# Transposed activations passed in beside the plain ones, the norm's row scale put on after the products, and two identity products in place of four at the end of the expert loop

## The chip, the cores and the metric

The kernel runs on one core of one Trainium2 chip. The metric is the time of the whole kernel on the device in microseconds, the median of several executions. One more execution was taken with the hardware profiler; all rows below are from it.

## The reference, cut to what matters

One decoder layer in float32 for 256 tokens of width 1024. The first half mixes tokens; the second half is a mixture of 32 experts of which each token takes 4.

```python
def rms_norm(x, g):
    y = xf * lax.rsqrt(jnp.mean(xf * xf, axis=-1, keepdims=True) + EPS)
    return (y * g.astype(jnp.float32)).astype(x.dtype)

def hybrid_mixer(x, mem, ...):
    h = rms_norm(x, g_mix)
    rq, rk, rv, rg, mq, mk, mv, cq, gl = jnp.split(h @ w_in, SPLIT_POINTS, axis=-1)
    ... retention(rq, rk, rv), moba_attention(rms_norm(mq), rms_norm(mk), mv)
    mk_, mv_ = jnp.split(rms_norm(mem, g_mem) @ w_mem_kv, 2, axis=-1)
    qc, kc = rms_norm(cq), rms_norm(mk_)          # cross-attention into mem
    gates = jax.nn.sigmoid(gl + b_gate)
    y = gates[0] * (o_ret @ w_br_ret) + gates[1] * (o_moba @ w_br_moba) + gates[2] * (o_mem @ w_br_mem)
    return x + y @ w_out

def moe_ffn(x, ...):   # top 4 of 32 experts: act(xt @ w_mlp1[e] + b1) @ w_mlp2[e] + b2, weighted, added to x
```

Since the row factor r = rsqrt(mean(x*x) + eps) is one number per token, (r * x * g) @ w equals r * ((x * g) @ w). Where a second norm follows per head (mq, mk, cq, ck), r falls out but for its epsilon, which becomes eps / (r * r).

## The kernel before, in words

The program is written by hand: each engine has its own instruction stream, and semaphores join them.

**Mixer.** `GROUPS` lists 23 products of 512 output columns. Each has one or two weight tiles ("units", 1 MB each, 512 rows x 512 columns). SyncE's queue loads them into a ring of four buffers `raw`; unit m waits until unit m-4 is used (`unit_used`). The activations stand as the stationary operand, transposed, in `hTf` (a view of the tile `PTs`). The first group, `rqk`, uses plain float32 products (two records each in the trace, L1180). All later groups split both operands: ScalarE makes a high part of the weights (`mix_hi`, function `mix_high`, L589), VectorE the rest (`rest`, function `mix_low`, L788), likewise `hTh` and `hTl` of the activations (and `mTh`, `mTl` for `mem`), and TensorE adds three products high x high, high x rest, low x high (L1184 to L1186). There are two buffers `mix_hi`, so the high part of unit m waits until unit m-2 is used.

The function `schedule()` writes out one list of steps, `STEPS`, that TensorE, ScalarE and VectorE all walk in that order: `split` (high and low part of a unit), `group` (the products and what takes them from PSUM), `task` (a block of transposes or an attention product). Groups come in the order rqk, mq, mk, cq, ck, cv, rv, mv, rg, gates, branches, out. A group's PSUM pair is one of two, taken in turn. Before `rqk`, x is squared and summed by row on ScalarE, a root and a reciprocal follow, VectorE scales the rows (`row_norm`, L775) into `hx`, TensorE transposes them (L1201, task `hT`), and VectorE takes them from PSUM times the gain into `hTf` (L880). The same is done with `mem` in the second set of `hT` tasks between `rqk` and `mq`. The groups rv, cv, mv and rg are copied from PSUM to `V` by ScalarE (L627); the gates by VectorE with the bias added (L831).

**Experts.** An "item" is one expert with up to 64 of its tokens. Each needs 12 tiles of 1 MB: eight `up` tiles (L1359) and four `down` tiles (L1365). They go through a ring of 17 slots on SyncE's queue (`merge_raw`, `gate_raw`, `prob_raw`, `raw`, `hi_raw`, `low_raw`, `mT` are names of slots); a slot's first load waits for the mixer to leave it, each later one until the tile in it is used. TensorE does the `up` of item j, then the `down` of item j-1, whose rows Y are then spread over the tokens by a product with a 0/1 matrix (scatter) and added to X by VectorE (L1035).

The last item is written out apart, after the loop: `up` (L1359), four transposes (L1452), X put into four PSUM banks by products with an identity (L1457), `down` of the item before with transposes in the middle (L1386), the scatter of that item's rows (L1466), `down` of the last item, and its scatter (L1479), all in the same four banks. ScalarE and VectorE copy the banks out (L754, L1127), and four stores follow. The last `down` tile is loaded as two halves of 512 KB (L520).

## Time and profile before

| what | value |
|---|---|
| median of three executions | 1252.67 us (1249.5 to 1253.37) |
| the profiled execution | 1252.45 us, span 1250.6 us |
| TensorE matmul busy | 1167.3 us, 93% |
| VectorE / ScalarE busy | 408.6 us / 224.2 us |
| moved by DMA | 452.85 MB, mean 362 GB/s |
| items | 32 (the products of L1359, the copies XG and the units hT each come to 32 items) |

The span runs from the first to the last instruction; the profiled execution's own time is 1.85 us more. The mixer takes about the first quarter, where DMA engines are half busy and TensorE is full; the experts take the rest, where both are near full, so neither busy share says alone which of them sets the time.

### The profile page before, as it was taken

To read this page: it belongs to the slowest core of one execution; us is meant where nothing else is said; L and a number is where in the kernel's file an instruction comes from. 1 tells how busy PE (TensorE), PEld (TensorE's weight loads), DVE (VectorE), ACT (ScalarE), POOL (GpSimd) and SP (SyncE) were. 2 spreads that over 40 slices of the span, in tenths; PEclk is the share of its full clock that TensorE was granted. 3 is DMA by queue.
4 is the path that set the end of the run, shared out by engine and by line. 5 is a ranking of instruction groups with operands and counts; after the bars stand their busy time and mean duration, and the time that the engine had idled before them with its cause. 6 is when DMAs were issued, how large, how long until landed. Compare 5 with 4: busy or idle time off the path is not lost.

```text
span 1250.6 us, 13535 instructions
## 1 busy us (share of the span) xinstructions
PE 1167.3 (93%) x5428; PEld 532.4 (43%) x5428; DVE 408.6 (33%) x679; ACT 224.2 (18%) x336; POOL 8.7 (1%) x17
## 2 busy tenths in 40 slices
PE   6999999999999999999999999899999998999997
PEld 3887777877333333333333333233333332332332
DVE  4665665764232322222222222222222222222221
ACT  3344446442011100100000110000000000000001
POOL 0100000000000000000000000000000000000000
PEclk9999999999999999999999999999999999999999
DMA  7654444579999999999999999999999999999996
GB/s 281 206 177 160 143 151 144 189 288 418 386 418 417 417 417 417 417 417 417 417 417 417 417 418 417 417 418 417 417 417 418 416 417 418 417 417 417 417 417 259
DMA packets 95460, 452.85 MB, mean 362 GB/s; under 512 B 7312, under 2 KB 7344, under 8 KB 62576
## 3 DMA queue, kind: packets, MB, share of 16 engines
q1 hardware_dynamic: 93664, 447.25, 89.0%
q10 hardware_dynamic: 960, 2.44, 0.6%
q0 software_dynamic: 784, 2.38, 0.6%
q8 instruction: 43, 0.70, 0.2%
q14 instruction: 9, 0.07, 0.0%
HBM read 450.99 MB, written 1.05 MB: 361 GB/s over the span
## 4 chain that ended last, share of the span: by engine, by line
PE 52%; DMA 41%; DVE 2%; ACT 2%; SPq 1%; issue 1%; ACTq 0%; DVEq 0%
PE PS L1359 13%; DMA merge_raw<-in_w_mlp 11%; DMA raw<-in_w_mlp 9%; PE PS L1365 9%; DMA gate_raw<-in_w_mlp 7%; DMA hi_raw<-in_w_mlp 7%; PE PS L1184 5%; PE PS L1185 5%; PE PS L1186 5%; PE PS L1395 4%; DMA prob_raw<-in_w_mlp 2%; DMA low_raw<-in_w_mlp 2%; DMA mT<-in_w_mlp 2%; PE PS L1337 1%; PE PS L1201 1%; PE PS L1180 1%
## 5 line engine op out<-in xcount | busy, mean ns | idle before, releaser
L1359 PE MATMUL PS<-merge_raw,XG 128*64 128x512 f32 x640 | 145.9, 597 | 8.0 <-DMA merge_raw<-in_w_mlp 7.5
L1100 DVE TENSOR_SCALAR hT<-PS 128x512 f32<-128x512 f32 x32 | 22.1, 691 | 380.7 <-PE PS L1359 380.7
L728 ACT ACTIVATE hT<-hT 128x512 f32<-128x512 f32 x31 | 19.5, 631 | 566.1 <-DVE hT L1100 566.1
L1359 PE MATMUL PS<-raw,XG 128*64 128x512 f32 x464 | 106.4, 597 | 6.3 <-DMA raw<-in_w_mlp 6.1
L788 DVE TENSOR_TENSOR rest<-raw,mix_hi 128x2048 fp32r<-128x2048 f32 x38 | 86.9, 2290 | 57.8 <-ACT mix_hi L589 57.7
L1028 DVE COPY XG<-PS 128x512 f32<-128x512 f32 x32 | 22.1, 691 | 240.1 <-PE PS L1344 240.1
L1184 PE MATMUL PS<-mix_hi,hTh 128*128 128x512 f32 x224 | 89.9, 401 | 3.1 <-DVE hTl L956 1.6
L1035 DVE TENSOR_TENSOR X<-X,PS 128x512 f32<-128x512 f32 x120 | 74.4, 681 | 51.9 <-PE PS L1395 51.9
L1185 PE MATMUL PS<-rest,hTh 128*128 128x512 f32 x224 | 89.2, 398 | 0.0
L1359 PEld LDWEIGHTS PS<-merge_raw,XG 128*64 128x64 f32 x640 | 43.1, 136 | 106.4 <-issue 78.4
L1186 PE MATMUL PS<-mix_hi,hTl 128*128 128x512 f32 x224 | 87.4, 390 | 0.0
L589 ACT ACTIVATE mix_hi<-raw 128x2048 fp32r<-128x2048 f32 x38 | 72.6, 1913 | 52.8 <-PE PS L1186 51.8
L1359 PE MATMUL PS<-hi_raw,XG 128*64 128x512 f32 x328 | 75.2, 597 | 3.9 <-DMA hi_raw<-in_w_mlp 3.8
L1365 PE MATMUL PS<-merge_raw,AT 128*64 128x512 f32 x280 | 64.6, 596 | 8.5 <-DMA merge_raw<-in_w_mlp 8.5
L1365 PE MATMUL PS<-raw,AT 128*64 128x512 f32 x256 | 59.4, 597 | 6.8 <-DMA raw<-in_w_mlp 6.8
L1359 PE MATMUL PS<-gate_raw,XG 128*64 128x512 f32 x264 | 61.2, 597 | 4.9 <-DMA gate_raw<-in_w_mlp 4.7
L1359 PEld LDWEIGHTS PS<-raw,XG 128*64 128x64 f32 x464 | 31.1, 136 | 78.6 <-issue 57.3
L1337 PE MATMUL PS<-hx,SG 128*64 128x512 f32 x256 | 60.4, 592 | 0.0
L714 ACT ACTIVATE Y<-PS 128x512 f32<-128x512 f32 x31 | 18.6, 599 | 230.3 <-PE PS L1365 230.3
L1395 PE MATMUL PS<-Y,ST 64*128 64x512 f32 x240 | 59.6, 615 | 0.0
L1184 PEld LDWEIGHTS PS<-mix_hi,hTh 128*128 128x128 f32 x224 | 41.9, 187 | 15.3 <-issue 2.8
L1365 PE MATMUL PS<-hi_raw,AT 128*64 128x512 f32 x176 | 40.9, 597 | 6.0 <-DMA hi_raw<-in_w_mlp 6.0
(274 smaller groups left out, 1225.2 us busy)
## 6 DMA issues: line engine op xcount, KB each, us to landing
merge_raw<-in_w_mlp SPq DMA_DIRECT2D x115, 1024.0 KB, 21.9
raw<-in_w_mlp SPq DMA_DIRECT2D x91, 1024.0 KB, 22.1
hi_raw<-in_w_mlp SPq DMA_DIRECT2D x65, 1024.0 KB, 22.1
gate_raw<-in_w_mlp SPq DMA_DIRECT2D x46, 1024.0 KB, 22.0
raw<-in_w_in SPq DMA_DIRECT2D x26, 1024.0 KB, 5.0
prob_raw<-in_w_mlp SPq DMA_DIRECT2D x23, 1024.0 KB, 22.1
mT<-in_w_mlp SPq DMA_DIRECT2D x22, 1024.0 KB, 21.7
low_raw<-in_w_mlp SPq DMA_DIRECT2D x21, 1024.0 KB, 21.9
```

The source lines that it names most:

```text
L589: act.activation(mix_high_part(m)[:, :], raw[m % MIX_RING][:, :], ACT.Copy).then_inc(wh_done, 1)
L788: dve.tensor_tensor(rest[m % MIX_RING][:, :], raw[m % MIX_RING][:, :], mix_high_part(m)[:, :].bitcast(F32), ALU.subtract)\
L1028: dve.tensor_copy(XG[:, :, :].rearrange("p (h c) s -> p h c s", h=2), banks[4].rearrange("p (c h s) -> p h c s", h=2, s=SL)).then_inc(xg, 1)
L1035: dve.tensor_tensor(X[:, t, 512 * n:512 * n + 512], X[:, t, 512 * n:512 * n + 512], scatter_bank(t, n), ALU.add)\
L1100: dve.tensor_scalar(glu, PS[:, 0:1024:2], LIMIT, None, ALU.min).then_inc(swi, 1)
L1184: pe.matmul(pair[gi_ % 2][:, t, :], parts[0][:, k, rows], wh, start=(k == 0), stop=False)
L1185: pe.matmul(pair[gi_ % 2][:, t, :], parts[0][:, k, rows], wl, start=False, stop=False)
L1186: mm = pe.matmul(pair[gi_ % 2][:, t, :], parts[1][:, k, rows], wh, start=False, stop=(k == kc - 1))
L1337: mm = pe.matmul(banks[3][n * SL:(n + 1) * SL, :], SG[:, t, :], hx[:, t, n * 512:(n + 1) * 512], start=(t == 0), stop=(t == 1))
L1359: mm = pe.matmul(PS[h * SL:(h + 1) * SL, n * 512:(n + 1) * 512], XG[:, u, :], tile[:, h * D + n * 512:h * D + (n + 1) * 512], start=False, ...
L1365: mm = pe.matmul(out[n * SL:(n + 1) * SL, :], parts[:, 2 * v + c, :], tile[:, c * D + n * 512:c * D + (n + 1) * 512], start=(v == 0 and c ...
L1395: pe.matmul(scatter_bank(t, n), ST[rows, t * P:(t + 1) * P], Y[rows, :], start=True, stop=True).then_inc(sc_pe, 1)
```

## The change

x and mem are also passed transposed (`xT`, `memT`, 1 MB each, made on the host). The mixer's `hTf` is now gain times `xT`, without the row scale. The row scale r is worked out later and put on where a product leaves PSUM: on `tq` for rqk, on `V`, on the gates. For the four normed groups the epsilon of the root is scaled instead (`eps2`). The 32 transposes of x and mem and what takes them from PSUM go. x itself is still loaded (it is the residual and gives r), and mem too (for its r). Eight products on a zeroed tile stand at TensorE's start. At the end, X goes through the identity only for the two banks that ScalarE copies out, placed inside `up`; for the other two VectorE adds X at the end. The scatter of item j-1 moves from ahead of the last `down` into its middle.

```diff
-    between = {"rqk": tasks(*[("hT", 1, t, kk) for t in tiles for kk in range(2)]),
+    between = {"rqk": [],
-    steps = tasks(*[("hT", 0, t, kk) for t in tiles for kk in range(2)])
+    steps = []
...
+        xT = hx[:, :, :].rearrange("p t (k s) -> p (t k) s", s=S)
+        memT = gates[:, 0, D:3 * D].rearrange("p (k s) -> p k s", s=S)
+        warm_tile = tq[1][:, 0, 0:P]
...
+                if m == 0:
+                    sp.dma_start(xT[:, 0:4, :], a["xT"][:, 0:4, :]).then_inc(xT_in[0], 16)
+                    sp.dma_start(w[:, 0:2, :], mixer_source(g, hk)[:, 0:2, :]).then_inc(first_half, 16)
+                    sp.dma_start(w[:, 2:4, :], mixer_source(g, hk)[:, 2:4, :]).then_inc(raw_in[0], 16)
+                    sp.dma_start(xT[:, 4:8, :], a["xT"][:, 4:8, :]).then_inc(xT_in[1], 16)
+                if m == 2:
+                    for t in range(TT):
+                        sp.dma_start(X[:, t, :], a["x"][0, t * P:(t + 1) * P, :]).then_inc(x_half[t], 16)
+                if m == 3:
+                    sp.dma_start(memT, a["memT"]).then_inc(memT_in, 16)
...
+            def head_roots(name, heads, n):
+                i, e = NORMS.index(name), TT * (name == "ck")
+                act.wait_ge(eps2_done, 1 + (name == "ck"))
+                for t in range(TT):
+                    cols = slice(16 * i + t * heads, 16 * i + (t + 1) * heads)
+                    ins = act.activation(stat[:, 1, cols], stat[:, 0, cols], ACT.Sqrt, bias=eps2[:, e + t:e + t + 1], scale=1.0 / n)
+                ins.then_inc(sd_done, 1)
...
+                    if g == "mq":
+                        act.wait_ge(mem_in, 16)
+                        row_squares("mem", mem)
+                    if g == "mk":
+                        act.wait_ge(hTf_done, 3)
+                        act.activation(mTh[:, :, :], hTf, ACT.Copy).then_inc(hTh_done, 1)
...
-                        act.activation(V[g][:, :, :], P2, ACT.Copy).then_inc(pair_sem(g), 1)
+                        for t in range(TT):
+                            ins = act.activation(V[g][:, t, :], P2[:, t, :], ACT.Copy,
+                                                 scale=stat[:, 2, 16 * norm + t:16 * norm + t + 1])
...
+            def with_gain(src, k0, k1, c):
+                dve.tensor_tensor(hTf[:, k0:k1, :], src[:, k0:k1, :],
+                                  gcol[:, c + k0:c + k1].rearrange("p (c o) -> p c o", o=1).to_broadcast([P, k1 - k0, S]),
+                                  ALU.mult).then_inc(hTf_done, 1)
...
+                    if g == "mk":
+                        dve.wait_ge(hTh_done, 2)
+                        dve.tensor_tensor(mTl[:, :, :], hTf, mTh[:, :, :].bitcast(F32), ALU.subtract).then_inc(hTl_done, 1)
...
-                            ins = dve.tensor_tensor(gates[:, t, 512 * i:512 * i + 512], P2[:, t, :], bg[:, i % 2, :], ALU.add)
+                            ins = dve.scalar_tensor_tensor(gates[:, t, 512 * i:512 * i + 512], P2[:, t, :], rx[:, t:t + 1], bg[:, i % 2, :],
+                                                           ALU.mult, ALU.add)
...
-                dve.tensor_copy(X[:, t, 512:D], banks[LAST_BANK[t, 1]]).then_inc(end_dve, 1)
+                dve.tensor_tensor(X[:, t, 512:D], X[:, t, 512:D], banks[LAST_BANK[t, 1]], ALU.add).then_inc(end_dve, 1)
...
+            pe.wait_ge(warm, 2)
+            for _ in range(8):
+                pe.matmul(banks[7][:, 0:P], warm_tile, warm_tile, start=True, stop=True)
...
             for u in range(W1U):
                 up(j, u)
-            pe.wait_ge(sc_add, 4 * (j - 1))
+                if u == 3:
+                    pe.wait_ge(sc_add, 4 * (j - 1))
+                    pe.wait_ge(at, j)
+                if u in (3, 5):
+                    t = (u - 3) // 2
+                    pe.matmul(banks[LAST_BANK[t, 0]], ident, X[:, t, 0:512], start=True, stop=False)
...
-            for t, n in quarters:
-                pe.matmul(banks[LAST_BANK[t, n]], ident, X[:, t, n * 512:(n + 1) * 512], start=True, stop=False)
...
-            pe.wait_ge(yc, j)
-            pe.wait_ge(st_act, j)
-            for t, n in quarters:
-                rows = slice(n * SL, (n + 1) * SL)
-                pe.matmul(banks[LAST_BANK[t, n]], STL[rows, t * P:(t + 1) * P], Y[rows, :], start=False, stop=False)
             pe.wait_ge(at, j + 1)
             for v in range(W2U):
                 tile, landed, count = last_down_tile(v)
+                if v == 2:
+                    pe.wait_ge(yc, j)
+                    pe.wait_ge(st_act, j)
+                    for t, n in quarters:
+                        rows = slice(n * SL, (n + 1) * SL)
+                        pe.matmul(banks[LAST_BANK[t, n]], STL[rows, t * P:(t + 1) * P], Y[rows, :], start=(n == 1), stop=False)
```

How the change moves instructions is shown at three places. First, SyncE's queue from its start. `X` is x, `hx` holds `xT` after the change, `gates` holds `memT`, and `raw0` to `raw3` are the ring. Before:

```order
L422 DMA X<-in_x 128x1024 x2
L439 DMA raw0<-in_w_in 128x4x512
L439 DMA raw1<-in_w_in 128x4x512
L442 DMA mem<-in_mem 128x2x1024
L439 DMA raw2<-in_w_in 128x4x512
L439 DMA raw3<-in_w_in 128x4x512
L439 DMA raw0<-in_w_in 128x4x512 [waits unit_used]
```

and after the change:

```order
L446 DMA hx<-in_xT 128x1024
L447 DMA raw<-in_w_in 128x2x512
L448 DMA raw<-in_w_in 128x2x512
L449 DMA hx<-in_xT 128x1024
L451 DMA raw<-in_w_in 128x4x512 x2
L454 DMA X<-in_x 128x1024 x2
L451 DMA raw<-in_w_in 128x4x512
L456 DMA gates<-in_memT 128x2048
L457 DMA mem<-in_mem 128x2x1024
L451 DMA raw<-in_w_in 128x4x512 [waits unit_used] x4
```

x has moved behind three units, and both copies of mem stand ahead of the fifth unit (the first that reuses a ring buffer).

Second, ScalarE from the high part of unit 2 (the first of group mq) to the roots of mq. L589 (L615 after) is `mix_high`, L572 (L598) the row squares of mem, L618 (L645) the high part of mem. Before:

```order
L589 ACTIVATE mix_hi0<-raw2 128x2048 [waits raw_in2]
L589 ACTIVATE mix_hi1<-raw3 128x2048 [waits raw_in3]
L618 ACTIVATE hTh<-PTs 128x2048 [waits bank_read2,bank_read3,bank_read1,bank_read0]
L589 ACTIVATE mix_hi0<-raw0 128x2048 [waits unit_used,raw_in0]
L589 ACTIVATE mix_hi1<-raw1 128x2048 [waits unit_used,raw_in1]
L618 ACTIVATE mTh<-PTs 128x2048 [waits bank_read2,bank_read3,bank_read1,bank_read0]
L622 ACTIVATE gates<-PS 128x1024 [waits sq_done,unit_used]
L563 ACTIVATE stat<-stat,misc 128x16 [waits ss_done,sq_done]
```

and after:

```order
L615 ACTIVATE mix_hi0<-raw0 128x2048 [waits unit_used,raw_in0]
L615 ACTIVATE mix_hi1<-raw1 128x2048 [waits unit_used,raw_in1]
L598 ACTIVATE gates,stat<-mem 128x1024 [waits sq_done,mem_in]
L598 ACTIVATE gates,stat<-mem 128x1024 [waits sq_done]
L578 ACTIVATE stat<-stat,misc 128x2 [waits sq_done]
L649 ACTIVATE gates<-PS 128x1024 [waits sq_done,unit_used]
L589 ACTIVATE stat<-stat,eps2 128x8 [waits eps2_done,ss_done,sq_done]
L589 ACTIVATE stat<-stat,eps2 128x8
L615 ACTIVATE mix_hi0<-raw2 128x2048 [waits unit_used,raw_in2]
L615 ACTIVATE mix_hi1<-raw3 128x2048 [waits unit_used,raw_in3]
L645 ACTIVATE mTh<-PTs 128x2048 [waits hTf_done]
```

The row squares of mem now stand in group mq, and mem's high part is one group later, behind the high parts of the two cq units (mem's low part on VectorE likewise).

Third, TensorE at the last item. L1359 (L1404 after) is `up`, L1365 (L1410) `down`, L1466 (L1517) the scatter of the item before. Before:

```order
L1359 MATMUL PS<-gate_raw,XG 64x512 x8
L1452 MATMUL PS<-misc,SS 128x128 x2
L1452 MATMUL PS<-misc,b_and_alibi 128x128 x2
L1457 MATMUL PS<-X,misc 128x512 x4
L1365 MATMUL PS<-prob_raw,AT 64x512 x4
L1365 MATMUL PS<-raw,AT 64x512 x4
L1386 MATMUL PS<-misc,hT 128x128 x4
L1365 MATMUL PS<-raw,AT 64x512 x8
L1466 MATMUL PS<-Y,b_and_alibi 128x512 x4
L1365 MATMUL PS<-raw,b_and_alibi 64x512 x4
L1365 MATMUL PS<-hi_raw,b_and_alibi 64x512 x12
L1479 MATMUL PS<-b_and_alibi 128x512 x4
```

and after:

```order
L1404 MATMUL PS<-merge_raw,XG 64x512 x12
L1498 MATMUL PS<-X,misc 128x512
L1404 MATMUL PS<-merge_raw,XG 64x512 x8
L1498 MATMUL PS<-X,misc 128x512
L1404 MATMUL PS<-gate_raw,XG 64x512 x8
...
L1410 MATMUL PS<-raw,AT 64x512 x8
L1410 MATMUL PS<-raw,b_and_alibi 64x512 x4
L1410 MATMUL PS<-hi_raw,b_and_alibi 64x512 x4
L1517 MATMUL PS<-Y,b_and_alibi 128x512 x4
L1410 MATMUL PS<-hi_raw,b_and_alibi 64x512 x8
L1527 MATMUL PS<-b_and_alibi 128x512 x4
```

Two identity products remain, inside `up`, and the first two `down` tiles of the last item now stand ahead of the scatter of the item before.

## Rows read from the trace of the kernel before

**Rows 1.** Windows: busy us (records) by engine, granted clock, DMA share, GB/s

```profile
200.00:250.00 50.00, 48.22 (x241) 39.90 (x240) 36.27 (x36) 29.37 (x32) 2.87 (x3) 1.00 0.50 160
600.00:1000.00 400.00, 366.63 (x1672) 122.80 (x1670) 94.05 (x191) 35.06 (x65) 0.00 (x0) 1.00 1.02 417
1239.00:1240.00 1.00, 1.00 (x6) 0.29 (x4) 0.00 (x0) 0.00 (x0) 0.00 (x0) 1.00 0.16 66
```

**Rows 2.** Chain that ended last: start us, us, what

```profile
540.60 24.36 DMA hi_raw<-in_w_mlp
...
1195.53 24.62 DMA gate_raw<-in_w_mlp
...
1222.73 3.44 PE PS L1457 x8
...
1233.96 0.61 ACT Y L714
...
1236.60 7.04 PE PS L1365 x32
```

**Rows 3.** Timeline of TensorE: start us, us, what [idle before <-releaser]

```profile
9.39 3.65 PE L1201 MATMUL PS<-misc,hx 128*128 128x128 f32 x16 [9.39 <-DVE hx L775]
14.02 15.85 PE L1180 MATMUL PS<-raw,PTs 128*128 128x512 f32 x32 [0.98 <-DVE PTs L880]
...
31.38 0.47 PE L1184 MATMUL PS<-mix_hi,hTh 128*128 128x512 f32 x1
...
43.46 0.48 PE L1184 MATMUL PS<-mix_hi,hTh 128*128 128x512 f32 x1
...
56.54 0.50 PE L1184 MATMUL PS<-mix_hi,hTh 128*128 128x512 f32 x1
...
67.84 1.04 PE L1201 MATMUL PS<-misc,tq 128*128 128x128 f32 x8
...
104.80 0.46 PE L1229 MATMUL PS<-V_rv,PTs 128*128 128x128 f32 x2 [1.16 <-issue]
```

**Rows 4.** Timeline of TensorE's weight loads within L1180

```profile
17.57 0.32 PEld L1180 LDWEIGHTS PS<-raw,PTs 128*128 128x128 f32 x1 [0.52 <-issue]
18.12 0.19 PEld L1180 LDWEIGHTS PS<-raw,PTs 128*128 128x128 f32 x1 [0.24 <-issue]
```

**Rows 5.** Timeline of ScalarE at the start, with the loads it waited for

```profile
5.28 1.06 ACT L597 ACTIVATE gates<-X 128x1024 f32<-128x1024 f32 x1 [2.12 <-DMA X<-in_x]
...
6.72 1.06 ACT L597 ACTIVATE gates<-X 128x1024 f32<-128x1024 f32 x1 [0.29 <-DMA X<-in_x]
...
14.71 1.06 ACT L572 ACTIVATE gates<-mem 128x1024 f32<-128x1024 f32 x1 [6.45 <-DMA mem<-in_mem]
...
20.11 1.91 ACT L589 ACTIVATE mix_hi<-raw 128x2048 fp32r<-128x2048 f32 x1 [0.26 <-DMA raw<-in_w_in]
```

**Rows 6.** Groups of 9 to 300 us, by form: mean ns of one

```profile
L788 DVE TENSOR_TENSOR rest<-raw,mix_hi 128x2048 fp32r<-128x2048 f32 x38 | 86.9, 2290 | 57.8 <-ACT mix_hi L589 57.7
L822 DVE TENSOR_TENSOR tq<-PS,stat 128x1024 f32<-128x1024 f32 x4 | 4.9, 1224 | 0.1
L618 ACT ACTIVATE hTh<-PTs 128x2048 fp32r<-128x2048 f32 x1 | 1.9, 1896 | 0.0
L666 ACT ACTIVATE oT_ret<-PS,gains 128x512 fp32r<-128x512 f32 x2 | 1.2, 667 | 0.0
L627 ACT ACTIVATE V_rv<-PS 128x1024 f32<-128x1024 f32 x1 | 1.0, 1023 | 3.6 <-PE PS L1186 3.6
```

**Rows 7.** Timeline of VectorE: low part of the first ck unit

```profile
64.45 2.29 DVE L788 TENSOR_TENSOR rest<-raw,mix_hi 128x2048 fp32r<-128x2048 f32 x1
```

**Rows 8.** Timeline of SyncE's queue, the last loads

```profile
1216.25 6.10 SPq L480 DMA_DIRECT2D hi_raw<-in_w_mlp  x2
1222.53 3.47 SPq L520 DMA_DIRECT2D hi_raw<-in_w_mlp  x2
```

**Rows 9.** Tile hi_raw, 1205 to 1251 us: four loads, the last two halves

```profile
DMA to landing us min/median/max: 15.5/17.9/21.1
```

More of the change, by code:

```diff
@@ L873, in _ @@
                 blocks = b.rearrange("p (c s) -> p c s", s=P)
[L874 to L883 removed]
+                if kind == "qT":
                     g, t = key[1:]
@@ L1501 @@
         del arrays[n]
+    for n in ("x", "mem"):
+        arrays[n + "T"] = np.ascontiguousarray(arrays[n][0].T.reshape(KC, P, S).transpose(1, 0, 2))
     arrays["decay"], arrays["alibi"], arrays["misc"] = host_constants()
```

118 lines of the change are left out of this document (59 added, 59 removed).

## The prediction

> **What bounds the kernel now.** I read the windows first, to see which resource is full in which stage. In the mixer TensorE is full (48.22 of 50 us) and the DMA engines are half idle (0.50): transfers wait for ring buffers that TensorE frees. In the expert loop the DMA engines are full (1.02, 417 GB/s) and TensorE has gaps (366.63 of 400 us) [rows 1]. The chain of waits says the same: up to about 540 us it runs on TensorE, then through weight transfers of 22 to 24 us each up to the last item, and from 1222.73 us on TensorE again, but for the copies of Y [rows 2]. The timeline of the start shows what there is to win: TensorE begins at 9.39 us with transposes, then rqk at 14.02, mq at 31.38, mk at 43.46 [rows 3]; before that the chain is load x, square, root, scale.
>
> A time saved on TensorE in the mixer reaches the end: the first expert loads wait for the mixer's last steps, and from there transfers run without a stop, so the whole stream starts earlier. A time saved after the last `up` counts only as far as the last tiles have landed.
>
> **The start, loads.** A fit of the landings [rows 5]: x's halves are there at 5.28 and 6.72 (1.39 MB issued by then, misc among it), mem at 14.71 (4.54 MB), unit 3 at 20.11 (6.63 MB). So landing = 3.2 us + MB / 0.40, within 0.4 us. Put on the new order: xT first half 5.3, unit 0 in halves 6.7 and 8.0, xT second half 9.3, unit 1 11.9, unit 2 14.5, x 17.1 and 19.8 (1 MB of decay and alibi tables, issued on ScalarE's queue after `hTh`, joins in), unit 3 22.4, memT 25.0, mem 27.7, unit 4 30.3.
>
> Here a rule speaks against the change. The rows give two loads of 512 KB landing 1.44 us apart [rows 5], the full rate, so halves cost nothing in my sum. The Trainium skill ("DMA: Bandwidth & Descriptors", section "Bandwidth") asks for loads of at least 1 MB for good efficiency and has 78% there, less below. By an estimate from that page of 1.9 us per half, the four halves would put everything behind them about 2 us later, unit 4 at 32.4 and the gain 2 us lower. Here the row decides.
>
> **The start, engines.** VectorE's gain product on half of xT: half of a 128x2048 tensor_tensor, 2.29/2 = 1.15 us [rows 6], so `hTf` is half ready at 6.5 and all at 10.5. rqk begins at 6.75, 7.3 us before its place now. Its 32 records are now 0.84 us apart (0.32 + 0.52) until 18, then 0.43 (0.19 + 0.24) [rows 4]: a factor of two, TensorE's levels of 1.2 and 2.4 GHz. About 4.6 records fell in the slow stretch, 4 us. With the same again rqk takes 15.7 us: done at 22.5. The low part of unit 2 (landed 14.5, high 1.9, low 2.3: 18.8) is ready. So mq starts at 22.5 instead of 31.38: 7.3 from the start and 1.6 from mem's 16 transposes that stood between. `mq` takes its 12.1 us with the rqk transposes behind it (31.38 to 43.46) [rows 3]: mk could start at 34.6. mk needs unit 4: landed 30.3, high part 1.9, low part 2.3 [rows 6] gives 34.6 too, since VectorE is free at about 30.8 (after low part of unit 3 at 26.7, tq 1.4 in two pieces, the gain product on memT 2.3). Both sides come out the same, which makes **mk at 34.65, a gain of 8.8 us**, robust: were TensorE faster, unit 4 would hold it.
>
> **After that.** ScalarE gets mem's squares (2.4 us) and root into group mq, VectorE loses mTl there; I carried both forward. The normed tq of mq is done at 42.8, qT of rqk at 44, the low part of unit 6 at 46.3, cq starts at 47.75 (56.54 less 8.8) [rows 3]. In group mk, ScalarE now has mTh (1.9) ahead of its square, and VectorE mTl (2.3) ahead of the reduce: square done 50.55, mTl 52.4, reduce 53.5, roots 54.1, tq 55.65, qT of mq 56.9, ret_s 57.8, low part of unit 8 at 60.1. Now that low part ends at 66.74 [rows 7] and ck can begin after the transposes at 68.9 [rows 3]: 2.1 us to spare. In the new program ck wants it at 60.05: **0.1 us lost**, spare used up. Behind ck nothing is added, VectorE waits for TensorE again.
>
> V copies: one of 128x1024 takes 1.02; two of 128x512 with a scale from memory, by the nearest row 0.667 each [rows 6], 1.2 to 1.33 together. TensorE waits for that copy at 104.80 [rows 3], and after rg ScalarE goes straight into work that a low part waits for; cv and mv have slack. **0.2 twice, 0.4 lost** (0 to 0.7). The gate products read the same PSUM and write the same tile: 0. The second root per group, 0.3 us, lies in slack. Start and mixer together: 8.8 - 0.1 - 0.4 = **8.3 us**.
>
> Bounds. Worse: the clock. From the first transpose at 9.39 to the rise at 18 were 8.6 us [rows 3, 4]; if it takes that from 6.75, 5.4 more records are slow, 2.3 us: gain 6.0. Better: transfers 1 us earlier and a fast clock: 9.3.
>
> **The end.** The identity products now cost 3.44 us on the chain [rows 2]. The wait for Y is another 0.65 (the copy at 1233.96 and its edges), and the scatter takes from there to 1236.60. The two identities left (0.86 each) stand where `up` waits for transfers and cost 0.1. If nothing else held, down of the last item would start at 1230.2. But its tiles: the second and third were issued from 1216.25 on (0.55 apart), the halves of the fourth from 1222.53 on (2.4 apart) [rows 8]; the four landings take 15.5 to 21.1 us, the middle two 35.8 together [rows 9]. Landing in order, about 2.5 us apart for a full tile, they take 19.1, 21.1, 16.5 and 15.5: 1235.35, 1237.9, 1239.0 and 1240.4, while the last bytes move in 1239 to 1240 [rows 1]; the first lands one tile (2.5 us at 417 GB/s) before, 1232.9. So: first tile 1232.9 to 1234.7, second 1235.35 to 1237.15, now the scatter 1.95 to 1239.1, third 1240.9, fourth 1242.7 instead of 1243.64. **0.95 us gained**; the scatter sits on the path after tile two, while TensorE idles ahead of tile one. Bounds: second tile at 1237.4, the longest landing: 1.1 us lost; held only by the last half (1240.4 + 0.9): 2.3 won. VectorE's add in place of a copy reads PSUM at the same pace: 0.
>
> **Sum.** 8.3 + 0.95 = 9.2 us off 1252.45, the profiled time (span 1250.6 and 1.85 around it): 1243.2; the median of the runs lies 0.2 above the profiled one, so **1243.4 us**, 0.7% faster. 0.3%, 3.8 us, is about what a measurement of this kernel can tell from no change.
>
> **Rivals.**
> (1) *The start gains less*: a slow clock through half of rqk, halves that land late, or the low part of unit 8 later than I have it (each 1 us there is 1 us at ck, spare being nil). For it: 2.1 us of spare used up. By the clock row alone 6.0 + 0.95: 1245.7; with 2 us more of lateness 1247.7. The Trainium skill ("TensorE: Matmul & The Clock Gate", Part 1) says that sustained activity releases the lower clock and idling brings it back; by it the eight products at the start would make this less likely, and the 2 us gap behind them more; in this trace only the rise at 18 can be seen. 0.25.
> (2) *The end gives all that TensorE saves*, 3.4 + 0.65: if the last tiles are landed by then. Against: tile landings above. 8.3 + 4.1 = 12.4, 1240.3. 0.06.
> (3) *The gain at the start is hidden*: if the expert loads did not start earlier, only the end counts, 1251.7. Against: DMA share 0.50 in the mixer, with loads gated by used units [rows 1]. 0.07.
> (4) *Slower, by one more item.* Both orders of rounding in the norm differ in the last bits; a token whose fourth and fifth expert are near a tie could switch. It costs when an expert's count crosses 64: 12 tiles more, 12.6 MB at 417 GB/s [rows 1] = 30 us, 1273.6. Now there are exactly 32 items, so no expert is above 64, with 32 tokens each on average. 0.02.
> My forecast (gain 8 to 11): 0.60.
>
> **Range.** Cases (1) and the forecast hold 0.85. From 12 us gained (case 2's foot, 1240.5) to 5 us (case 1 with the end's loss, 1247.5). Faster: 0.60 + 0.24 + 0.06 = 0.90; the same: case 3 and a foot of case 1, 0.08; slower 0.02.
>
> **What will show it.** First rqk product at 6.75, mq near 22.5, mk near 34.65 held at once by VectorE's low part and by TensorE; no or little wait ahead of ck; the start of V's consumers 0.2 later than shifted. The distance from mk's start to the first expert product lengthened by under 1 us. At the end an idle ahead of the first and second last-item tiles with DMA as releaser, and none ahead of the third. The prediction is wrong if decay tables, x and mem push unit 4 beyond 32, if TensorE stays slow past 11 us, or if VectorE falls behind beyond ck.

## The result and the profile after

The changed kernel takes **1247.18 us** (median of 12 executions, 1245.95 to 1250.21), the kernel before on the same chip 1252.12 (12 executions, 1249.16 to 1253.37). That is 4.9 us or 0.4% by the medians. The ratio over all executions is 0.9968, 95% interval 0.9957 to 0.9978, which is 2.8 to 5.4 us: a small gain, but clear of no change. The two figures differ because the executions of the kernel before gather at two times (last section), and its median lies in the upper one. I had forecast 1243.4, a gain of 9.2 us. The direction was right, and the size was off by a factor of two: the measured time lies at the upper end of the stated range.

The profiled execution took 1247.71 us (span 1245.9), against 1252.45 before: 4.74 us less. The lead, which is how much earlier the changed kernel reaches the same point of the program, shows where the gain arises and where it is lost. TensorE's timeline at the starts that [rows 3] shows of before (start us, us, what, idle before and what ended it):

```profile
1.08 3.78 PE L1181 MATMUL PS<-tq 128*128 128x128 f32 x16 [1.08 <-DVE tq L830]
8.03 1.19 PE L1228 MATMUL PS<-raw,PTs 128*128 128x512 f32 x1 [3.17 <-DMA raw<-in_w_in]
...
23.86 0.79 PE L1232 MATMUL PS<-mix_hi,hTh 128*128 128x512 f32 x1
...
36.14 0.48 PE L1232 MATMUL PS<-mix_hi,hTh 128*128 128x512 f32 x1
...
49.15 0.50 PE L1232 MATMUL PS<-mix_hi,hTh 128*128 128x512 f32 x1
...
60.35 1.04 PE L1249 MATMUL PS<-misc,tq 128*128 128x128 f32 x8
61.86 0.47 PE L1232 MATMUL PS<-mix_hi,mTh 128*128 128x512 f32 x1 [0.48 <-DVE rest L826]
...
98.16 0.46 PE L1274 MATMUL PS<-V_rv,PTs 128*128 128x128 f32 x2 [1.40 <-issue]
```

| start of | before | after | lead | lead forecast |
|---|---|---|---|---|
| first product of rqk | 14.02 | 8.03 | 6.0 | 7.3 |
| mq | 31.38 | 23.86 | 7.5 | 8.9 |
| mk | 43.46 | 36.14 | 7.3 | 8.8 |
| cq | 56.54 | 49.15 | 7.4 | 8.8 |
| ck | 68.64 | 61.86 | 6.8 | 8.7 |
| transposes behind the wait for oT_moba | 213.10 | 206.72 | 6.4 | 8.3 |
| first product of the experts | 305.90 | 300.96 | 4.9 | 8.3 |
| issue of the last two loads | 1222.53 | 1217.99 | 4.5 | 8.3 |
| last scatter | 1244.31 | 1239.48 | 4.8 | 9.2 |

Three things stand out. The first product comes 1.3 us later than forecast. Between 206 and 301 us 1.4 us are lost where the change touches nothing. And the end of the program gives 0.3, not 0.95.

*The loads at the start.* Windows of after: us, busy us (records) of TensorE, its weight loads, VectorE, ScalarE and GpSimd, granted clock, DMA share, GB/s:

```profile
3.00:4.00 1.00, 1.00 (x6) 1.00 (x6) 0.00 (x0) 0.16 (x1) 0.00 (x0) 1.00 0.57 168
4.00:5.00 1.00, 0.86 (x5) 0.56 (x3) 0.00 (x0) 0.00 (x0) 0.00 (x0) 1.00 0.81 198
```

The same two windows of before show 375 and 427 GB/s:

```profile
3.00:4.00 1.00, 0.00 (x0) 0.00 (x0) 0.00 (x0) 0.16 (x1) 0.00 (x0) 1.00 0.96 375
4.00:5.00 1.00, 0.00 (x0) 0.00 (x0) 0.00 (x0) 0.00 (x0) 0.00 (x0) 1.00 1.07 427
```

So 0.44 MB less has been moved between 3 and 5 us, which at 0.40 MB per us is 1.1 us, and everything behind is late by 1.3 to 1.5 us: the high parts that begin on a landing stand at 15.96 (unit 2, forecast 14.5), 23.79 (unit 3, 22.4) and 31.55 (unit 4, 30.3). ScalarE's timeline after, to be read beside [rows 5]:

```profile
15.96 1.91 ACT L615 ACTIVATE mix_hi<-raw 128x2048 fp32r<-128x2048 f32 x1 [2.24 <-DMA raw<-in_w_in]
18.89 1.06 ACT L633 ACTIVATE gates<-X 128x1024 f32<-128x1024 f32 x1 [1.01 <-DMA X<-in_x]
...
23.79 1.91 ACT L615 ACTIVATE mix_hi<-raw 128x2048 fp32r<-128x2048 f32 x1 [1.31 <-DMA raw<-in_w_in]
31.55 1.92 ACT L615 ACTIVATE mix_hi<-raw 128x2048 fp32r<-128x2048 f32 x1 [5.84 <-DMA raw<-in_w_in]
```

*The clock.* Windows of after, same columns:

```profile
206.00:208.00 2.00, 1.28 (x9) 1.10 (x9) 1.93 (x5) 0.61 (x2) 0.00 (x0) 0.87 0.23 90
208.00:210.00 2.00, 2.00 (x7) 1.61 (x6) 0.00 (x0) 1.65 (x3) 0.00 (x0) 0.50 0.00 0
210.00:212.00 2.00, 2.00 (x9) 1.60 (x8) 1.21 (x1) 2.00 (x2) 0.00 (x0) 0.78 0.00 0
```

TensorE falls to its lower level, 1.2 GHz, right behind this wait:

```profile
206.72 1.60 PE L1249 MATMUL PS<-misc,hx 128*128 128x128 f32 x8 [1.91 <-DVE oT_moba L998]
207.98 0.78 PE L1232 MATMUL PS<-mix_hi,hTh 128*128 128x512 f32 x1
208.55 0.63 PE L1233 MATMUL PS<-rest,hTh 128*128 128x512 f32 x1
208.98 0.63 PE L1234 MATMUL PS<-mix_hi,hTl 128*128 128x512 f32 x1
```

The products then stand 0.43 us apart where 0.23 is usual. In before the same wait is 1.78 us, and the clock reads 1.00 behind it:

```profile
213.10 1.25 PE L1201 MATMUL PS<-misc,hx 128*128 128x128 f32 x8 [1.78 <-DVE oT_moba L956]
```

```profile
214.00:216.00 2.00, 2.00 (x12) 1.70 (x11) 0.30 (x1) 2.00 (x3) 0.00 (x0) 1.00 0.04 12
```

Both kernels fall once more, in the router (from 288 us after, from 294 us before), and lose the same there.

*The operations that carry the row scale*, for [rows 6] (groups by form: busy us, mean ns of one, idle before):

```profile
L880 DVE SCALAR_TENSOR_TENSOR gates<-PS,stat,bg 128x512 f32<-128x512 f32 x12 | 8.4, 744 | 2.7 <-PE PS L1234 2.6
L656 ACT ACTIVATE V_rv<-PS,stat 128x512 f32<-128x512 f32 x2 | 1.3, 683 | 3.6 <-PE PS L1234 3.6
```

*The end*, for [rows 2, 8]. TensorE's timeline of after from the first `down` tile of the last item on, and SyncE's queue:

```profile
1229.00 1.94 PE L1410 MATMUL PS<-raw,b_and_alibi 128*64 128x512 f32 x8 [0.69 <-DMA raw<-in_w_mlp]
1231.35 1.94 PE L1410 MATMUL PS<-hi_raw,b_and_alibi 128*64 128x512 f32 x8 [0.41 <-DMA hi_raw<-in_w_mlp]
1233.21 1.99 PE L1517 MATMUL PS<-Y,b_and_alibi 64*128 64x512 f32 x8
1235.13 3.65 PE L1410 MATMUL PS<-hi_raw,b_and_alibi 128*64 128x512 f32 x16
1239.48 1.99 PE L1527 MATMUL PS<-b_and_alibi 64*128 64x512 f32 x8 [0.70 <-ACT b_and_alibi L782]
```

```profile
1217.99 3.34 SPq L535 DMA_DIRECT2D hi_raw<-in_w_mlp  x2
```

The pattern is as forecast (waits on a DMA ahead of the first two tiles, none ahead of the third), but the time from the issue of the last loads to the last scatter is 21.49 us, against 21.78 before.

### The profile page after: what moved, and what is told of

Its sections match the earlier page's. It is cut to its first block, busy times and chain, and to the rows that moved or that the text cites. A ratio compares the mean times of both kernels' runs of the same rounds, so it can differ in the third digit from the quotient of the medians.

```text
span 1245.9 us, 13489 instructions
## 1 busy us (share of the span) xinstructions
PE 1166.1 (94%) x5408; PEld 531.5 (43%) x5408; DVE 407.1 (33%) x674; ACT 225.8 (18%) x344; POOL 8.7 (1%) x17
## 2 busy tenths in 40 slices
DMA packets 95908, 454.95 MB, mean 365 GB/s; under 512 B 7376, under 2 KB 7408, under 8 KB 62896
## 4 chain that ended last, share of the span: by engine, by line
PE 50%; DMA 41%; SPq 3%; DVE 3%; ACT 2%; issue 2%; ACTq 0%; DVEq 0%
PE PS L1404 13%; DMA raw<-in_w_mlp 13%; DMA merge_raw<-in_w_mlp 9%; DMA hi_raw<-in_w_mlp 9%; PE PS L1410 8%; PE PS L1234 5%; PE PS L1232 5%; PE PS L1233 4%; PE PS L1440 4%; DMA gate_raw<-in_w_mlp 4%; DMA prob_raw<-in_w_mlp 2%; DMA mT<-in_w_mlp 2%; DMA low_raw<-in_w_mlp 2%; SPq L495 2%; PE PS L1382 1%
## 5 line engine op out<-in xcount | busy, mean ns | idle before, releaser
L1404 PE MATMUL PS<-merge_raw,XG 128*64 128x512 f32 x640 | 145.9, 597 | 8.2 <-DMA merge_raw<-in_w_mlp 8.0
L1404 PE MATMUL PS<-raw,XG 128*64 128x512 f32 x464 | 106.4, 597 | 6.7 <-DMA raw<-in_w_mlp 6.4
L1404 PEld LDWEIGHTS PS<-merge_raw,XG 128*64 128x64 f32 x640 | 43.1, 136 | 106.5 <-issue 79.1
L615 ACT ACTIVATE mix_hi<-raw 128x2048 fp32r<-128x2048 f32 x38 | 72.6, 1912 | 46.2 <-PE PS L1234 30.3
L1404 PE MATMUL PS<-hi_raw,XG 128*64 128x512 f32 x328 | 75.2, 597 | 4.1 <-DMA hi_raw<-in_w_mlp 3.7
L1410 PE MATMUL PS<-merge_raw,AT 128*64 128x512 f32 x280 | 64.6, 596 | 8.3 <-DMA merge_raw<-in_w_mlp 8.3
L1410 PE MATMUL PS<-raw,AT 128*64 128x512 f32 x256 | 59.7, 598 | 7.4 <-DMA raw<-in_w_mlp 7.3
L1404 PEld LDWEIGHTS PS<-raw,XG 128*64 128x64 f32 x464 | 31.1, 136 | 78.9 <-issue 56.7
L1404 PE MATMUL PS<-gate_raw,XG 128*64 128x512 f32 x264 | 61.0, 597 | 3.6 <-DMA gate_raw<-in_w_mlp 3.4
L1410 PE MATMUL PS<-hi_raw,AT 128*64 128x512 f32 x176 | 40.9, 597 | 6.4 <-DMA hi_raw<-in_w_mlp 6.4
```

The costliest lines, as they stand in the source:

```text
L615: act.activation(mix_high_part(m)[:, :], raw[m % MIX_RING][:, :], ACT.Copy).then_inc(wh_done, 1)
L1404: mm = pe.matmul(PS[h * SL:(h + 1) * SL, n * 512:(n + 1) * 512], XG[:, u, :], tile[:, h * D + n * 512:h * D + (n + 1) * 512], start=False, ...
L1410: mm = pe.matmul(out[n * SL:(n + 1) * SL, :], parts[:, 2 * v + c, :], tile[:, c * D + n * 512:c * D + (n + 1) * 512], start=(v == 0 and c ...
```

## The experiments

Times are medians of whole executions. The kernel before ran beside each group on the same chip; its executions gather around 1249.2 and 1252.3 us (last section), so its median moves between 1250.0 and 1252.1. I therefore give the distance to the changed kernel's 1247.18 as well, though the groups ran on four chips. The intervals of the single edits overlap that of the changed kernel (0.9957 to 0.9978), so a distance of 1 to 3 us is a hint by itself, and I read mechanisms from the traces.

**Start alone, end alone, before again.** The first two take one half of the diff each: all of the mixer's part with the old ending, and the old mixer with the new ending.

> The start of the change (transposed inputs, row scale after the products), with the last item as it was before. Theory A: the change's gain of 4 to 5 us is nearly all from the start, and the losses against my sum are there too: rqk begins at about 8.0 instead of 6.75 because the first weights land late, ck waits 0.5 us, and the remainder goes to dips of TensorE's clock. Expected then: mk 7.3 us earlier than before, first expert product 5 to 6.5 us earlier, time 3.5 to 5 us below before. Rival B: start and end are both worth about half: then this run is only about 2.5 us below before.

> The last item of the change alone (two identity products inside the up products, the scatter of the item before moved into the last down products), all else as before. By my sum 0.95 us is gained, because the last tiles land 2.5 us apart and TensorE ends 3.1 us behind the last but one of them. Rival: everything TensorE saves counts, 4 us. Second rival: it gives nothing or loses up to 1 us, if the second tile lands later. Measured by last up product to last scatter: 23.3 us from the first last-item product to the last scatter's start minus 38.1 before would be read from the trace; in the time it should be 0.5 to 1.5 us below before, which five rounds may not tell from none.

> The kernel before, unchanged, for a second profile and more times. The twelve known times of before fall in two clusters, at 1249.3 and at 1252.7, while those of the change lie within 1246 to 1247.7 but for one of 1250.2. Theory: the clusters differ by dips of TensorE's clock in the mixer (1.4 us each, one seen in the profile of the change at 208 us), by the pace of the weight stream, or by the start. A profile from the other cluster shows which: with dips, the distance between two mixer milestones differs by 1.4 us; with the stream, the mixer is the same and the expert loop 3 us shorter. If the start differs, the first product is earlier by about 3 us. The ratio should be 1.000.

Measured: start alone 1247.75 us (ratio 0.9975, 0.9966 to 0.9985), end alone 1249.57 (0.9995, 0.9985 to 1.0005), before again 1250.82 (0.9996, 0.9985 to 1.0007), with 1252.01 beside them. The start carries the gain; the end is too small for a time (the median of the end alone is low only because seven of its twelve executions lie in the lower gathering of the kernel before). The traces measure it: from the issue of the last two loads to the last scatter, the old ending takes 21.78, 21.77 and 22.24 us (before, before again, start alone). The new one takes 21.49 in the changed kernel, 21.08 with the end alone, and 21.48 to 21.78 in the seven later profiles that keep it. The medians are 21.54 and 21.78, a gain of 0.2 to 0.3 us, where my sum has 0.95.

The trace of the start alone holds a second finding. There the clock also falls at 144 and at 176 us, behind waits of 1.47 and 1.54 us that are 1.02 and 1.03 in before (the changed kernel's own profile has waits of 1.47 and 1.44 us there and no fall):

```profile
144.00:146.00 2.00, 2.00 (x11) 1.42 (x9) 1.55 (x1) 0.42 (x1) 0.10 (x1) 0.78 0.54 187
146.00:148.00 2.00, 2.00 (x6) 1.56 (x5) 1.97 (x3) 0.00 (x0) 0.00 (x0) 0.50 0.10 31
```

**The scatter ahead of the last `down`.** In the changed kernel the scatter of the item before stands between the second and third tile of the last item, on the path. TensorE idles 0.69 and 0.41 us ahead of the first two, so I put it there.

```diff
-                if v == 2:
-                    pe.wait_ge(yc, j)
-                    pe.wait_ge(st_act, j)
-                    ... scatter of item j-1 ...
+            pe.wait_ge(yc, j)
+            pe.wait_ge(st_act, j)
+            ... scatter of item j-1 ...
             pe.wait_ge(at, j + 1)
```

> The whole change, but the scatter of the item before stands ahead of the last down products again. My reading: in the changed kernel TensorE waits for the last item's first two tiles (0.69 and 0.41 us) and then spends 1.95 us on the scatter while tile three is already there. Ahead of the first tile the scatter would fill part of the first wait: Y is ready at 1228.96, when tile one lands as well, so the scatter begins 0.04 later and everything behind it follows without a wait: scatter to 1230.95, four tiles to 1238.1 instead of 1238.8. Expected: the last scatter 0.7 us earlier relative to the first product of the last item, the time 0 to 1 us below the changed kernel. Rival: the move was worth something, then this is slower by about 1 us.

Measured: 1245.57 us (1244.33 to 1248.9), ratio 0.9963 (0.9949 to 0.9977). In its chain the `down` products now run without a break behind the scatter:

```profile
1226.99 0.61 ACT Y L745
1227.60 0.04 issue
1227.64 1.99 PE PS L1513 x8
1229.63 7.04 PE PS L1410 x32
```

From last issue to last scatter it takes 20.65 us, 0.8 less than in the changed kernel; the three kernels that contain this edit later repeat it (20.71, 20.67, 20.75). The median fell by 1.6, more than the trace accounts for; the rest is not explained, and is less than the spread of the executions.

**Without the row scale on V and the gates.** This kernel leaves the row scale out of V and of the gates, with the old copy and the old addition.

```diff
-                        for t in range(TT):
-                            ins = act.activation(V[g][:, t, :], P2[:, t, :], ACT.Copy, scale=...)
-                        ins.then_inc(pair_sem(g), 1)
+                        act.activation(V[g][:, :, :], P2, ACT.Copy).then_inc(pair_sem(g), 1)
...
-                            ins = dve.scalar_tensor_tensor(gates[...], P2[:, t, :], rx[:, t:t + 1], bg[:, i % 2, :], ALU.mult, ALU.add)
+                            ins = dve.tensor_tensor(gates[...], P2[:, t, :], bg[:, i % 2, :], ALU.add)
```

> The changed kernel with the old copies of V (one of 1,024 columns) and the old additions of the gates (two tensors, no row scale); it leaves the row scale out of V and of the gates. Two theories of TensorE's fall to its lower level at 206 to 212 us in the changed kernel. A: it comes from the waits that the longer gate operations lengthened (1.47 and 1.44 us where 1.02 and 1.03 stood). Then here the waits are back at 1.02 and 1.03, no window of the mixer shows a granted clock under 1, the run clocks are at .999 as in the kernel before, and the time is 0.4 us less for V and the waits and 1.5 us less for the clock: 1245.3. B: it has nothing to do with them. Then the waits shorten, the fall stays in some executions, and the time is 1246.8.

Measured: 1245.09 us (1243.02 to 1246.15), ratio 0.9955 (0.9941 to 0.9968), 2.1 us under the changed kernel. It works on the same 32 items and moves the same 454.95 MB, so the times can be compared. The waits are back at 1.12, 1.11 and 1.78 us, the gate operation takes 684 ns, and the window that fell reads 1.00:

```profile
L875 DVE TENSOR_TENSOR gates<-PS,bg 128x512 f32<-128x512 f32 x12 | 7.7, 684 | 2.4 <-PE PS L1228 2.3
```

```profile
208.00:210.00 2.00, 2.00 (x11) 1.61 (x10) 0.65 (x1) 2.00 (x2) 0.00 (x0) 1.00 0.00 0
```

Theory A, but not in every execution: four of six have a mean clock of 0.998 or 0.999, two have 0.996; in the changed kernel it is 0.993 to 0.997.

**The waits filled.** To tell a wait from the operation that lengthens it, the waits stay here and TensorE works in them.

```diff
+                if key in (("sc", 4), ("sc", 8), ("pT", 10)):
+                    pe.wait_ge(pair_free[(gi_ + 1) % 2], (gi_ + 1) // 2)
+                    for _ in range(14 if kind == "pT" else 10):
+                        pe.transpose(pair[(gi_ + 1) % 2][:, 0, 0:P], ident, ident)
```

> The changed kernel with TensorE kept busy in the three longest waits of the gate stretches: 10 transposes of the identity ahead of the products of scores at 143.62 and 174.09, and 14 ahead of the transposes at 206.72, into the accumulators that the next group will use. If idle time of TensorE brings the lower level, the fall at 206 to 212 (and those at 144 to 148 and 174 to 178 seen with the start alone) is gone, the run clocks are at .999, and the time is 1.5 to 2.5 us less: 1245.2. If the fall has another cause, it stays, and the time is 1247.2, or more where the fillers hold a product up.

Measured: 1244.58 us (1243.44 to 1248.23), ratio 0.9959 (0.9945 to 0.9972), 2.6 us under the changed kernel. The longest wait is cut to 0.38 us of idling, and the clock stays up:

```profile
204.38 1.69 PE L1247 MATMUL PS<-misc 128*128 128x128 f32 x14
206.44 1.25 PE L1253 MATMUL PS<-misc,hx 128*128 128x128 f32 x8 [0.38 <-DVE oT_moba L998]
```

```profile
208.00:210.00 2.00, 2.00 (x10) 1.64 (x9) 0.00 (x0) 2.00 (x2) 0.00 (x0) 1.00 0.04 8
```

So idling brings the fall, and it costs 1.4 us (lead 6.4 to 4.9 in the table). All the profiles together say the same: the fall behind the third wait stands in all eight whose three waits are as in the changed kernel (1.90 or 1.91 us for the third), and in none of the three with the old mixer (1.78 us) nor of the five with the operations shortened or the waits filled. Three limits. Four of the nine executions here still take 1246.5 to 1248.2 us at a clock of 0.993 to 0.997. This profile also lacks the fall in the router, which both kernels' profiles show, so not all of the 2.6 us is the three waits. And the length of a wait alone doesn't decide: the changed kernel waits 1.55 us for VectorE's low part ahead of 128.87 us, and no fall follows; which of the three waits have to be shorter was not separated.

**18 products ahead of the first.** The eight end at 4.86 us and TensorE idles 3.17 us; the next products run at the lower level. Here `range(8)` became `range(18)`.

> The changed kernel with 18 products ahead of the first one of the weights in place of 8, so that TensorE works until some 7.8 us and waits no longer (3.17 us of idle time before). If it is idle time ahead of the first products that leaves them at the lower level, their records stand .43 apart from the first one, and the first group ends 2.4 us earlier, at 22.0. Theory A: the third group then is held by the low part of its first unit, which is ready at 35.8 us whatever TensorE does, and the time falls by 0.3 us: 1246.9. Theory B: that unit moves with the ring, and the whole 2.4 us arrive at the end: 1244.8. If the level has nothing to do with it, the first products stay .85 apart and the time is 1247.2.

Measured: 1247.79 us (1246.3 to 1253.31), ratio 0.9979 (0.9966 to 0.9992). The level did what idle time predicts: the weight loads stand 0.43 us apart from the start (0.19 + 0.24, compare [rows 4]), where the changed kernel has 0.85 until 13.1 us, and mq starts at 21.43 instead of 23.86. First the changed kernel, then this one:

```profile
9.02 0.33 PEld L1228 LDWEIGHTS PS<-raw,PTs 128*128 128x128 f32 x1 [0.52 <-issue]
...
13.54 0.19 PEld L1228 LDWEIGHTS PS<-raw,PTs 128*128 128x128 f32 x1 [0.24 <-issue]
```

```profile
8.96 0.19 PEld L1228 LDWEIGHTS PS<-raw,PTs 128*128 128x128 f32 x1 [0.24 <-issue]
```

But the 2.4 us went into one wait, and the clock fell behind it:

```profile
32.99 1.91 ACT L615 ACTIVATE mix_hi<-raw 128x2048 fp32r<-128x2048 f32 x1 [7.28 <-DMA raw<-in_w_in]
```

```profile
37.37 0.77 PE L1232 MATMUL PS<-mix_hi,hTh 128*128 128x512 f32 x1 [2.60 <-DVE rest L826]
37.94 0.63 PE L1233 MATMUL PS<-rest,hTh 128*128 128x512 f32 x1
```

Theory A is right that unit 4 holds TensorE, and understates it: the unit even landed at 32.99 instead of 31.55. That the units behind it, issued earlier now, share the engines with it is the likely reason, but was not tested. mk starts 1.2 us later than in the changed kernel.

**Unit 0 in one piece, the gains second, the halves of xT in one piece each.** These three look for what slows the loads from 3 to 5 us.

```diff
-                    sp.dma_start(w[:, 0:2, :], mixer_source(g, hk)[:, 0:2, :]).then_inc(first_half, 16)
-                    sp.dma_start(w[:, 2:4, :], mixer_source(g, hk)[:, 2:4, :]).then_inc(raw_in[0], 16)
+                    sp.dma_start(w, mixer_source(g, hk)).then_inc(raw_in[0], 16)
... (TensorE waits for the whole unit)
```

> The changed kernel with the first unit of weights loaded by one transfer of 1 MB in place of two of 512 KB. In the changed kernel the engines moved 168 and 198 GB/s between 3 and 5 us, in the kernel before 375 and 427. Theory A: the halves cost this. Then the rate is back over 370 here, the unit lands whole at 8.0 us, everything behind it lands 1.2 us earlier (unit 1 at 12.1, unit 2 at 14.7), and the time is 1246.3. Theory B: it is the transposed input or the short rows of the gains ahead of them. Then the rate stays under 250 in those 2 us, the unit lands at 9.2, the first product starts there, and the time is 1247.2 to 1248.2.

```diff
-            act.dma_start(gains[:, :], a["gains"]).then_inc(gains_in, 16)
             act.dma_start(misc[:, :], a["misc"]).then_inc(const_in, 16)
+            act.dma_start(gains[:, :], a["gains"]).then_inc(gains_in, 16)
```

> The changed kernel with the small load of the gains issued behind the constants, as in the kernel before, where it now stands ahead of them. Theory A: the gains' short rows ahead of everything keep the engines at 168 to 240 GB/s from 3 to 5 us. Then the rate in those 2 us is over 370 here, the first half of the first unit lands at 6.8 us and unit 1 at 12.2, though the gains may land as late as 6.9 and the first product start at 8.2. Theory B: the rate has to do with the transposed input: it stays under 250, and the first half lands at 7.9.

```diff
+    arrays["xT"] = np.ascontiguousarray(arrays["xT"].reshape(P, 2, KC // 2, S).transpose(1, 0, 2, 3))
-                    sp.dma_start(xT[:, 0:4, :], a["xT"][:, 0:4, :]).then_inc(xT_in[0], 16)
+                    sp.dma_start(xT[:, 0:4, :], a["xT"][0]).then_inc(xT_in[0], 16)
```

(and the second half likewise).

> The changed kernel with the transposed x laid out in memory so that each of its two halves is one piece of 512 KB (in the changed kernel a half is 128 rows of 4 KB that stand 8 KB apart). Theory A: the stride costs the rate between 3 and 5 us. Then it is over 370 here, the first half of the first unit lands at 6.8 us in place of 7.9, and the first product starts at 7.0. Theory B: the gains or the order of the loads costs it. Then the rate stays under 250 and the first product starts at 8.0.

Rates from 3 to 5 us: unit 0 whole 198 and 187 GB/s, gains second 246 and 345, xT in pieces 382 and 411. The last one:

```profile
3.00:4.00 1.00, 1.00 (x6) 1.00 (x6) 0.00 (x0) 0.16 (x1) 0.00 (x0) 1.00 1.01 382
4.00:5.00 1.00, 0.87 (x5) 0.57 (x3) 0.00 (x0) 0.00 (x0) 0.00 (x0) 1.00 1.08 411
```

```profile
7.11 7.09 PE L1228 MATMUL PS<-raw,PTs 128*128 128x512 f32 x12 [2.24 <-DMA raw<-in_w_in]
```

The whole unit doesn't bring the rate back; its first product is at 9.49 and its time 1248.57 us (ratio 0.9985, 0.9975 to 0.9995), so the halves help. The stride of xT is the main cause: the three profiles without it move 0.77 to 0.79 MB in these 2 us. Without it the first product is at 7.11, 0.1 us from the expectation and 0.4 of my forecast, unit 2 lands 0.9 us earlier (15.06), and mk starts at 35.06. Putting the gains second helps the rate in part (unit 2 at 15.50, 0.46 earlier; the changed kernel and the eight others that keep both stride and order of gains move 0.37 to 0.42 MB in these 2 us, this one 0.59) but delays the first product to 8.39, so my second theory for that run, no effect, is wrong too. The single executions took 1249.34 (gains) and 1245.49 us (pieces). The pieces were then timed:

> The changed kernel with each half of the transposed x in one piece of memory, once more, now timed. In the one look at it the third group began at 35.06 us in place of 36.14. If the start sets the end, the time is 1.1 us less than the changed kernel's 1247.18: 1246.1. If the 1.1 us go into later waits, 1247.2.

Measured: 1245.98 us (1244.48 to 1246.86), ratio 0.9956 (0.9943 to 0.9969), 1.2 us under the changed kernel, as expected, though with five executions this is not clear of noise. In this profile mk starts at 35.84, 0.3 us early and not 1.1, since TensorE's first products stayed longer at the lower level; so the time agrees better than its mechanism.

**Adding up.** Fills and scatter ahead together; the same with the 18 products and the load of mem behind unit 5 (`if m == 5:`; memT stays behind unit 3); and all five edits, with 16 products.

> The changed kernel with the three waits filled (as in the run that filled them) and the scatter of the item before the last ahead of the last down products. If the two gains are independent, their sum: 2.6 us for the waits and 0.8 for the scatter, 1243.8. If the scatter's gain was one of the stream of weights alone, 1244.6 as with the waits filled.

> The same, and 18 products ahead of the first one of the weights, and the load of mem issued behind unit 5 in place of unit 3. With the 18 products alone the second group ended 2.4 us earlier, but unit 4 landed at 33.0 us, its low part came at 37.2 and TensorE waited 2.60 us, with a fall of its clock behind it. Theory A: 1 MB less ahead of it brings unit 4 2.6 us forward, to 30.4, its low part to 34.6, the third group to 34.8 (36.14 in the changed kernel), without a fall of the clock: 1.4 us less than the run beside it, 1242.4. Theory B: the wait stays (unit 4 shares the engines with units 5 and 6, which are now issued earlier too), and the clock falls at 36 to 42 as before: 1244.5.

> The kernel with the waits filled, the scatter ahead, the products ahead of the first weights (16, since those weights land some 1.1 us earlier) and the late load of mem, and the halves of the transposed x in one piece each. The fourth edit alone brought the first product from 8.0 to 7.1. If the start's gain adds up with the others, the third group begins at 33.7 (34.75 without it) and the time is 1.0 us less than 1243.45: 1242.5. If unit 4 waits for its place in the ring rather than for the engines, the third group stays at 34.7 and the time at 1243.4.

Measured: fills and scatter **1244.54** (1242.79 to 1247.72; ratio 0.9959, 0.9944 to 0.9973), no better by the median than the fills alone: the 0.8 us that the trace shows at the end (20.71) is within the noise of this set, where three of seven executions have a clock of 0.997 and over 1246.6 us. With products ahead and mem late **1243.45** (1242.4 to 1246.33; 0.9947, 0.9932 to 0.9961): mk starts at 34.75, within 0.1 us of theory A, and no fall of the clock up to 286 us. All five **1241.38** (1240.42 to 1244.98; 0.9927, 0.9914 to 0.9939), mk at 33.58 (expected 33.7), 5.8 us under the changed kernel by the medians and 9.4 under the kernel beside it. Its interval lies clear of the changed kernel's: a version that beats both. Its first products:

```profile
6.80 1.52 PE L1229 MATMUL PS<-raw,PTs 128*128 128x512 f32 x3 [0.39 <-DMA raw<-in_w_in]
```

## Why the prediction was off

Against the 9.2 us of my sum stand 4.74 of the profiled executions. By its own steps:

- **"The start, loads": failed, 1.3 to 1.5 us.** I took the new loads at the rate that [rows 5] show for x, which is one piece of memory per load, and put "xT first half 5.3, unit 0 in halves 6.7". The transposed half is 128 rows of 4 KB that stand 8 KB apart, and the rate fell to half between 3 and 5 us. Laid out in pieces, the rate came back and the first product stood at 7.11 (forecast 6.75). The rule that I weighed, the Trainium skill's advice in "DMA: Bandwidth & Descriptors" (section "Bandwidth") to load at least 1 MB at a time, would have given about the right lateness for another reason: with xT in pieces the loads of 512 KB ran at 382 and 411 GB/s, and with the strided xT the whole unit at 198 and 187, so the measurement decides against it here. The Trainium skill's page "DMA: Bandwidth & Descriptors" (section "Latency and other measured facts") tells of copies that lose rate where their rows stand megabytes apart, and advises to pad the pitch or lay tiles out contiguously; in this kernel a pitch of 8 KB cost the rate, and contiguous pieces brought it back.
- **"The start, engines": mostly right.** rqk took 15.8 us (forecast 15.7), and at mk TensorE (36.14) and the low part of unit 4 (33.50 + 2.29 = 35.79) came out within 0.4 us of each other, as forecast. TensorE stayed at the lower level until 13 us, past the 11 us that I had named as a sign; that is one slow record more than in before. The lead at mk is 1.5 us short, 1.3 of it from the loads. "Robust" was right too: made faster, TensorE was held by unit 4 and won nothing.
- **"After that", ck: the direction right, mis-sized by 0.5 us.** The spare is used up and ck waits on the low part of unit 8, 0.48 us at its products; between cq and ck the lead falls from 7.39 to 6.78, where I had 0.1 lost. About half of that is a misreading of mine: I let ck begin at 68.9 in before, the modelled end of the transposes [rows 3] (67.84 + 1.04), but its first product stands at 68.64, so the spare was 1.9 us and not 2.1.
- **V and gates: the sum right, the parts not.** Two copies of half a V take 683 ns each (forecast 667), and TensorE waits 1.40 us instead of 1.16: 0.24 where 0.2 was forecast. "The gate products: 0" is wrong: with a scale the operation takes 744 ns in place of 684, and where TensorE waits for what follows them on VectorE, 1.02 became 1.47 and 1.03 became 1.44. Two operations account for 0.12 of that; at the first of these waits the other 0.33 is that VectorE comes later, against TensorE, to the low part ahead of them (139.75 + 2.29 us), and without both scales the waits are 1.12 and 1.11. From ck to 206 us the lead falls by 0.4, the forecast amount: 0.1 up to V's consumers (98.16 against 104.80) and 0.3 from there to 143.62.
- **The clock: missing from the sum, 1.4 us.** My bound on it looked only at the start. The fall at 206 comes behind a wait that was already 1.78 us long and is 1.91 now. Taking the lengthened operations away or filling the waits takes it away in all five profiles, and in most executions by their mean clock. So the sign that I had named, under 1 us more from mk to the first expert product, failed: it is 264.8 us against 262.4. The Trainium skill ("TensorE: Matmul & The Clock Gate", Part 1) says that idling brings the lower clock back; I named that rule for the 2 us gap at the start and did not apply it to the waits that my edits lengthen. By both experiments the trace agrees with the rule's direction.
- **"The end": mechanism right, mis-sized, 0.3 for 0.95.** The idle times stand where I put them, but the landings were too early in my sum. I had the first tile of the last item begin 10.4 us behind the issue of the last two loads (1232.9 against 1222.53) and the second 12.8; they begin 11.0 and 13.4 us behind it (1229.00 and 1231.35 against 1217.99), and what follows is later by as much. The wait ahead of the first tile is 0.69 us and not 2.7, because TensorE already waits for tiles in the `down` of the item before (0.60 us ahead of its last).
- **The stream of weights: 0.4 us.** From the first expert product to the issue of the last loads the changed kernel took 917.03 us, before 916.63; over all profiles it is 915.6 to 917.6, with no relation to the edit that I could find.

Together 1.5 + 0.5 + 1.4 + 0.65 + 0.4 = 4.5 us, the distance from 9.2 to 4.7. Rival 1, a start that gains less, is what happened in part (I gave it 0.25); the fall of the clock far from the start was in none of my cases. Of these parts, the loads and the clock are shown by experiments, ck and the end are read from the traces; that the stride of the first half matters and not that of the second was not separated, and why the fall comes in some executions only stays open.

## What to carry to other kernels

Price a new load by rows of a load with the same layout in memory, not of the same size. An operation made longer by a tenth, off the busy engine, has a second price if TensorE waits for it: look for waits that it stretches, since the clock can fall behind them (here behind 1.46 to 1.91 us, at 1.4 us each), and filling them cost nothing here. After moving one engine forward at the start, move the transfers that its next wait hangs on as well: 18 products alone won nothing, with mem's load later the next group began 1.4 us earlier.
